# Eleven expert steps instead of twelve, in another order, with the row fills and four conditioning units moved

## The chip, the core and the metric

The kernel runs on one core of a Trainium2 chip. The metric is the device time of one execution in microseconds (us). The core has TensorE (PE in the profile; its weight loads are PEld), VectorE (DVE), ScalarE (ACT), GpSimd (POOL) and SyncE (SP), each with its own instruction stream, and 16 DMA engines, which serve the transfers that SP, POOL and ACT issue. Engines wait for each other on semaphores, all written by hand.

## The reference

Two token groups (512 prompt tokens, 32 sample tokens; 544 together, width 1024) go through two layers. Layer 0 mixes by pooling, layer 1 by attention over shared keys and values. Each mixer is followed by a grouped mixture of 16 experts:

```python
def _moe(h, w_router, b_router, w_gate, w_up, w_down):
    ...   # scores, best group of 4 experts, the 2 best experts in it, their weights: combine
    for e in range(N_EXPERTS):
        act = jax.nn.silu(h @ w_gate[e]) * (h @ w_up[e])
        term = combine[..., e:e + 1] * (act @ w_down[e])
        y = term if y is None else y + term
    return y
```

and every norm is modulated by a shift, a scale and a gate, which come from a conditioning vector:

```python
def _adaln(c, w, b, n):
    return jnp.split(jax.nn.silu(c) @ w + b, n, axis=-1)
```

Each of the 544 tokens picks 2 experts, so 1088 rows go through the experts of a layer. Everything is float32. One expert has three matrices of 2 MB (gate, up, down).

## The kernel before

**Order of the stages.** Conditioning and pooling mixer (0 to 125 us), routing, expert stage of layer 0 (179 to 484), gather and combination, the projections to keys, values and queries (518 to 740), attention, output projection, routing, expert stage of layer 1 (1029 to 1317), gather, combination and output.

**Experts in places and steps.** The tokens' rows are sorted by expert into the DRAM table `xs_d` (a scatter by POOL, line 677). A step of TensorE works on 128 rows. The 16 experts are handed to 16 places by their row counts. `PATTERN` (line 56) says how places are laid into steps. `B`: one place of 128 rows, one step. `P`: two places of 64 rows, one step. The third kind is a triple over two steps: 96 rows of a first expert beside 32 of a middle one, then the middle one's other rows beside a third expert. `LANES[n]` lists what step n holds (place, first row, rows, offset), `PLACE_CAP` the capacity of a place, `PLACE_STEP` the step that uses it last, `PLACE_ROW` where its results go in the table `ys_d`. Experts 0 and 1 always get places 0 and 1, since their weights are fetched before the routing is known. An expert with more rows than its place holds gets further passes of up to 128 rows at the end of the stage (`n_ov`, TensorE lines 969 to 1000), with their weights loaded one after the other.

**Inside a step** (TensorE, `experts`, line 927 on): up product of step n (line 898), the token rows of step n + 1 turned (line 890), first half of gate product n + 1, the activations of n turned (line 923), second half of gate n + 1, down product n. A product is 8 slices of 512 columns (line 898); with two experts in a step each slice is made of pieces of 64 or 32 rows, each against its own expert's weights.

**Weights.** The ring in SBUF has six slots of 2 MB: two for gate (0, 1), two for up (2, 3), two for down (4, 5). Place q uses slot q % 2 of each kind, so its loads can be issued only when place q - 2 has been used by that product. SP issues them in one fixed order of turns (gate 0; then up n, gate n + 1, down n for each step n); a turn issues a load for each place whose predecessor was last used in step n. All these loads are line 436.

**Tokens.** POOL reads the rows of step n + 2 from `xs_d` (line 686) once those of step n are turned, and stores the 128 result rows of step n into `ys_d` (line 707). In layer 0, before its last two steps, it also issues three fills (line 700), which write 1280 rows of `ys_d` that no step writes (10 x 128 rows of 4 KB, 5.2 MB), so that the gather reads defined numbers. Behind the stage it gathers two rows per token (line 724).

**Conditioning units.** The 14336 columns of all shifts, scales and gates are 28 units of 2 MB weights (SP) and 16 matmuls (line 807); four make a group, which VectorE adds to its bias (`stage_ada`, line 1614), ACT stores to DRAM (`store_ada`, line 1275) and POOL spreads to all partitions (`load_ab`, lines 655 to 659). `EARLY = 20` units run before the experts of layer 0 through the ring. The other 8 run between the projection's products (line 1079), behind those listed in `ADA_AFTER`, through one buffer, `ada_late`.

## Time and profile before

| | us |
|---|---|
| time before, median of 3 runs (1346.20 to 1351.35) | 1348.87 |
| the profiled execution | 1353.39 |
| its span, first to last instruction | 1351.5 |
| TensorE busy (81% of the span) | 1095.9 |
| VectorE / ScalarE / POOL busy | 408.2 / 234.0 / 188.7 |
| DMA traffic | 359.68 MB, 266 GB/s in the mean |

Times in rows are us from the start of the span. A TensorE piece "x32" counts 32 matmul records; a float32 product of 8 slices shows as 16 of them when it is not divided. In the view of one source line, the last line gives the time from a transfer's issue to its landing. "Issue" in the chain is time for which the profile shows no other cause; TensorE's waits for weights show as that.

### The profile page before, as it was taken

How to read it: one execution, taken by the hardware profiler on the slowest of the kernel's cores; microseconds unless marked ns; L12 is line 12 of the kernel's file. 1: busy time of each engine (PE TensorE's matmuls, PEld its weight loads, DVE VectorE, ACT ScalarE, POOL GpSimd, SP SyncE). 2: the span in 40 equal slices, each digit the busy share in tenths (PEclk: the TensorE clock that was granted, in tenths of full speed). 3: DMA queues.
4: the chain of work that ended last, by engine and by line, in shares of the span. 5: the costliest groups of instructions: out<-in, count | busy, mean ns of one | idle time of the engine just before them, and what ended most of it. 6: DMA issues, size and time to landing. Idle time of an engine off the chain costs nothing.

```text
span 1351.5 us, 13239 instructions
## 1 busy us (share of the span) xinstructions
PE 1095.9 (81%) x5104; PEld 516.6 (38%) x5104; DVE 408.2 (30%) x876; ACT 234.0 (17%) x491; POOL 188.7 (14%) x329
## 2 busy tenths in 40 slices
PE   3898289999989627999997798679827999998990
PEld 0455144443323213444454344444413434433330
DVE  3645710101001038255116565332562010010005
ACT  2121010010000023111112565211200100010011
POOL 6100210000000030000011863220021000000003
PEclk8897689999989767999999799889958999999995
DMA  9999878998989883555442400955136799899955
GB/s 361 391 416 388 329 241 325 426 368 355 372 338 420 318 303 102 202 188 190 154 156 70 115 1 1 284 143 228 57 151 218 290 422 380 346 389 343 423 226 214
DMA packets 53532, 359.68 MB, mean 266 GB/s; under 512 B 7187, under 2 KB 7683, under 8 KB 34428
## 3 DMA queue, kind: packets, MB, share of 16 engines
q1 hardware_dynamic: 32512, 285.79, 53.8%
q0 software_dynamic: 19424, 72.53, 15.8%
q8 instruction: 42, 0.69, 0.2%
q10 hardware_dynamic: 1532, 0.49, 0.2%
q14 instruction: 22, 0.18, 0.0%
HBM read 330.26 MB, written 34.29 MB: 270 GB/s over the span
## 4 chain that ended last, share of the span: by engine, by line
PE 71%; DVE 10%; DMA 7%; issue 5%; POOL 4%; ACT 2%; SPq 0%; ACTq 0%; POOLq 0%; DVEq 0%
PE pb L898 37%; PE pb L1079 15%; PE pb L807 3%; DMA ring<-in_ada_w_dram 2%; POOL ring L771 2%; PE pb L890 2%; PE pb L837 2%; PE pb L1028 1%; PE pb L1176 1%; PE pb L1233 1%; POOL xs_d L677 1%; DVE h L1856 1%; DMA mod<-in_cache_k_dram 1%; PE pb L1013 1%; PE pb L923 1%
## 5 line engine op out<-in xcount | busy, mean ns | idle before, releaser
L898 PE MATMUL pb<-ring,h 128*32 128x512 f32 (+2 forms) x1344 | 348.4, 610 | 30.2 <-DVE h L1856 23.8
L1079 PE MATMUL pb<-ring,hT_raw 128*128 128x512 f32 x512 | 226.7, 600 | 1.3 <-DVE hT_raw L1667 0.8
L898 PEld LDWEIGHTS pb<-ring,h 128*32 128x32 f32 (+2 forms) x1344 | 128.6, 146 | 215.8 <-issue 214.6
L898 PE MATMUL pb<-ring,hT_raw 128*32 128x512 f32 (+2 forms) x672 | 172.1, 601 | 14.1 <-issue 12.6
L1079 PEld LDWEIGHTS pb<-ring,hT_raw 128*128 128x128 f32 x512 | 96.9, 192 | 118.0 <-issue 116.4
L1870 DVE COPY hT_raw<-pb 128x512 f32<-128x512 f32 x24 | 16.6, 692 | 364.0 <-PE pb L898 364.0
L898 PEld LDWEIGHTS pb<-ring,hT_raw 128*32 128x32 f32 (+2 forms) x672 | 64.0, 146 | 118.6 <-issue 116.8
L707 POOL DMA_DIRECT2D ys_d<-hT_raw x24 | 13.0, 544 | 548.0 <-DVE hT_raw L1870 548.0
L807 PE MATMUL pb<-ring,cT 128*32 128x512 f32 x448 | 60.5, 668 | 21.2 <-DMA ring<-in_ada_w_dram 21.2
L1864 DVE TENSOR_TENSOR h<-pb,h 128x512 f32<-128x512 f32 x24 | 16.6, 692 | 177.8 <-PE pb L898 177.8
L1370 ACT ACTIVATE h<-pb 128x512 f32<-128x512 f32 x24 | 14.3, 597 | 291.8 <-PE pb L890 291.8
L837 PE MATMUL pb<-ident,h 128*128 128x128 f32 (+1 forms) x160 | 28.0, 326 | 43.5 <-DVE h L1662 33.9
L771 POOL TENSOR_TENSOR ring<-gainb,ring 128x128 f32<-128x128 f32 (+3 forms) x64 | 53.4, 864 | 19.8 <-DVE mx L2049 19.7
L837 PEld LDWEIGHTS pb<-ident,h 128*128 128x128 f32 (+1 forms) x160 | 23.3, 200 | 54.1 <-DVE h L1662 35.7
L1386 ACT ACTIVATE hT_raw<-pb 128x512 f32<-128x512 f32 x24 | 14.3, 597 | 165.7 <-PE pb L898 165.7
L954 PE MATMUL pb<-x,ident 128*128 128x512 f32 x16 | 12.9, 980 | 36.2 <-DVE stage L1614 18.5
L1523 ACT ACTIVATE ring<-ring,mx 128x128 f32<-128x128 f32 (+3 forms) x64 | 35.4, 554 | 24.4 <-DVE mx L2049 24.4
L1152 PE MATMUL pb<-h,hT_raw 64*128 64x128 f32 (+3 forms) x128 | 32.3, 521 | 6.5 <-DVE mx L2049 6.0
L1382 ACT ACTIVATE hT_raw<-pb 128x512 f32<-128x512 f32 x24 | 14.3, 597 | 133.4 <-PE pb L923 133.4
L807 PEld LDWEIGHTS pb<-ring,cT 128*32 128x32 f32 x448 | 13.9, 117 | 60.2 <-issue 44.1
L1287 ACT ACTIVATE h<-x 128x1024 f32<-128x1024 f32 (+1 forms) x20 | 21.0, 1050 | 84.7 <-DVE x L1683 62.8
L738 POOL DMA_DIRECT2D ring<-f_d x8 | 7.1, 894 | 193.8 <-PE pb L1083 193.8
(329 smaller groups left out, 1111.7 us busy)
## 6 DMA issues: line engine op xcount, KB each, us to landing
ring<-in_w_up_dram SPq DMA_DIRECT2D x32, 2048.0 KB, 12.2
ring<-in_w_down_dram SPq DMA_DIRECT2D x32, 2048.0 KB, 12.0
ring<-in_w_gate_dram SPq DMA_DIRECT2D x32, 2048.0 KB, 10.6
ring<-in_ada_w_dram SPq DMA_DIRECT2D x24, 2048.0 KB, 10.1
ys_d<-hT_raw POOLq DMA_DIRECT2D x24, 512.0 KB, 10.9
ring<-in_kv_ada_w_dram SPq DMA_DIRECT2D x4, 2048.0 KB, 9.9
ring<-in_w_kvf_dram SPq DMA_DIRECT2D x4, 2048.0 KB, 13.5
h<-xs_d POOLq DMA_DIRECT2D x14, 512.0 KB, 8.3
```

Of the source, the lines that this page charges most:

```text
L771: g.tensor_tensor(nfm[s][b], maskp[:, SEQ - w:SEQ], nfb[:, 2 * j + s, 0:b + 1, :].rearrange("p t k -> p (t k)"), ALU.subtract).then_inc(at ...
L807: last = T.matmul(bank[32 * j:32 * j + 32, :], cT[:, 2 * u + k, :], w[:, k, j, :], start=(u == 0 and k == 0), stop=(u == 3 and k == 1), ti ...
L837: last = T.transpose(pb[2 + b][:, c * P:c * P + rows[t]], half_cols(src, t, 4 * b + c), ident[0:rows[t], 0:rows[t]])
L890: last = T.transpose(pb[half][:, c * P:(c + 1) * P], xg[:, par, 4 * half + c:D:KC], ident[:, :])
L898: last = T.matmul(bank[c0:c0 + c, :], lhs[:, c0:c0 + c], w[:, cols], start=start, stop=stop, tile_position=(0, c0))
L1079: last = T.matmul(bank[:, :], hT[:, k, col[t]:col[t] + P], w[:, k * 512:(k + 1) * 512], start=(k == 0), stop=(k == KC - 1))
L1152: last = T.matmul(pb[2 * (m % 2) + s][:, 0:w], qT[q, j, b * P:(b + 1) * P], kT[q, j, 0:w], start=True, stop=True)
L1287: A.activation(h[0:r, t, :], x[0:r, t, :], ACT.Square, accum_out=ssq[0:r, t:t + 1]).then_inc(squares, 1)
L1370: A.activation(xgT[:, g % 2, 0:4, :], pb[0][:, :].rearrange("p (c t) -> p c t", c=4), ACT.Copy).then_inc(E.xt_act, 1)
L1523: A.activation(S_sb[:, i, 0:w], S_sb[:, i, 0:w], ACT.Exp, bias=mx[:, i, 0:1], scale=-1.0, accum_out=rs[:, j % 2, TP * s + b, 0:1]).then_in ...
L1864: V.tensor_tensor(hact, pb[4][:, :], sg, ALU.mult).then_inc(E.hact, 1)
L1870: V.tensor_copy(ysb[:, g % 2, 512:1024], pb[6][:, :]).then_inc(E.ys_dve, 1)
```

## The change

Steps: the new pattern is B, triple, pair, B, triple, pair, triple, B: eleven steps. The middle expert of a triple now has 32 rows in the first step and 64 in the second, so its place has 96 rows, and the third has 64. The capacity of a place is looked up in a table (`place_cap`, 16 memsets on POOL) instead of derived from ranks. The fills move ahead of the dispatch of layer 0, behind a wait for the first up weights, which are now the last of the first six loads. `EARLY` goes from 20 to 16: conditioning units 16 to 19 (group 4, shift and scale of layer 1's first norm) run behind the experts, as do their staging and storing; the late units have two buffers, and the first is loaded as soon as the last down product is done. The gather buffers `yg` and a scratch row move to other parts of the ring.

```diff
-    PATTERN = "BBPBBBPBTPB"
+    PATTERN = "BSPBSPSB"
...
             LANES.append([(q, 0, 96, 0), (q + 1, 96, 32, 0)])
-            LANES.append([(q + 1, 0, 32, 32), (q + 2, 32, 96, 0)])
-            PLACE_CAP += [96, HALF, 96]
-            PLACE_ROW += [n * P, n * P + 96, (n + 1) * P + 32]
+            LANES.append([(q + 1, 0, HALF, 32), (q + 2, HALF, HALF, 0)])
+            PLACE_CAP += [96, 96, HALF]
+            PLACE_ROW += [n * P, n * P + 96, (n + 1) * P + HALF]
...
-    EARLY = 20
-    ADA_AFTER = (1, 3, 6, 8, 11, 13, 16, 18)
+    EARLY = 16
+    ADA_AFTER = (0, 1, 2, 3, 5, 6, 7, 8, 11, 13, 16, 18)
     ada_slot = [n % 6 for n in range(EARLY)]
+    late_buf = [0, 1] * 4 + [1] * 4
...
-        ada_late = rf[:, 13312:17408]
+        ada_late = [rf[:, 17408:21504], rf[:, 13312:17408]]
...
             def late_unit(n):
+                b = late_buf[n - EARLY]
                 if n == EARLY:
-                    sp.wait_ge(combined, NT)
+                    sp.wait_ge(E.down, 2 * NSTEP)
+                elif n == EARLY + 1:
+                    sp.wait_ge(combined, NT - 1)
                 else:
-                    sp.wait_ge(unit_used, n)
...
-                order = ["u0", "u1", "d0", "d1", "g0", "g1"] if layer == 0 else ["u0", "d0", "u1", "d1", "g0", "g1"]
+                order = ["d0", "d1", "g0", "g1", "u0", "u1"] if layer == 0 else ["u0", "d0", "u1", "d1", "g0", "g1"]
...
                 if layer == 0:
+                    sp.wait_ge(E.up, NSTEP)
                     for u in range(2):
-                        sp.wait_ge(E.gate, PLACE_STEP[NE - 2 + u] + 1)
                         load(u, proj_src[u])
...
+            def fill_rows():
+
+                for slot in range(2, 4):
+                    pool.wait_ge(slot_loaded[slot], 16 * (before0[slot] + 1))
+                for j in range(0, NOV, TP):
+                    m = min(TP, NOV - j) * P
+                    g.dma_start(ys_d[(NSTEP + j) * P:(NSTEP + j) * P + m, :], x_prompt[0, 0:m, :]).then_inc(rows_filled, 16)
...
                 for n in range(NSTEP):
-                    if layer == 0 and n == NSTEP - 2:
-                        for j in range(0, NOV, TP):
-                            m = min(TP, NOV - j) * P
-                            g.dma_start(ys_d[(NSTEP + j) * P:(NSTEP + j) * P + m, :], x_prompt[0, 0:m, :]).then_inc(rows_filled, 16)
...
+            fill_rows()
             dispatch(0)
...
             ada(3, [3])
-            ada(4, [0, 1])
             pe.wait_ge(consts, 1)
             pe.wait_ge(small_loaded, SMALL)
             route(0)
-            ada(4, [2, 3])
             ranks(0)
```

**TensorE, the start of an expert stage (layer 0).** A product of one expert shows as pieces of 128 rows (`128x512`), of a pair as `64x512`, of 32-row pieces as `32x512`. Before, from step 0's second half on:

```order
L890 MATMUL pb<-ident,h 128x128 x8
L898 MATMUL pb<-ring,h 128x512 x4
L923 MATMUL pb<-ident,h 128x128 x4
L898 MATMUL pb<-ring,h 128x512 x4
L898 MATMUL pb<-ring,hT_raw 128x512 x8
L898 MATMUL pb<-ring,h 128x512 x8
L890 MATMUL pb<-ident,h 128x128 x8
L898 MATMUL pb<-ring,h 64x512 x8
L923 MATMUL pb<-ident,h 128x128 x4
L898 MATMUL pb<-ring,h 64x512 x8
```

The same place in the changed kernel:

```order
L905 MATMUL pb<-ident,h 128x128 x8
L913 MATMUL pb<-ring,h 32x512 x16
L938 MATMUL pb<-ident,h 128x128 x4
L913 MATMUL pb<-ring,h 32x512 x16
L913 MATMUL pb<-ring,hT_raw 128x512 x8
L913 MATMUL pb<-ring,h 32x512 x32
L905 MATMUL pb<-ident,h 128x128 x8
L913 MATMUL pb<-ring,h 64x512 x8
L938 MATMUL pb<-ident,h 128x128 x4
L913 MATMUL pb<-ring,h 64x512 x8
```

Step 1 was one expert and is now the first half of a triple; step 2 was a pair and is now its second half.

**SP, expert weights in the densest part of the stage.** Before, round the triple and the last pair (places 13, 14, 15):

```order
L436 DMA ring<-in_w_gate_dram 128x4096
L436 DMA ring<-in_w_down_dram 128x4096
L436 DMA ring<-in_w_up_dram 128x4096 x2
L500 TENSOR_LOAD tabi
L500 ISA x2
L436 ISA
L436 DMA ring<-in_w_gate_dram 128x4096
L436 DMA ring<-in_w_down_dram 128x4096 x2
L436 DMA ring<-in_w_up_dram 128x4096
```

In the changed kernel, places 4 to 8 (the gate load ahead of these rows is place 6's):

```order
L437 DMA ring<-in_w_gate_dram 128x4096
L437 DMA ring<-in_w_down_dram 128x4096 x2
L437 DMA ring<-in_w_up_dram 128x4096 x2
L504 TENSOR_LOAD tabi
L504 ISA x2
L437 ISA
L437 DMA ring<-in_w_gate_dram 128x4096
L437 DMA ring<-in_w_down_dram 128x4096 x2
L437 DMA ring<-in_w_up_dram 128x4096
```

A step that sets two places free stood beside steps that set one free; now two such steps follow each other.

**TensorE, behind the experts of layer 0.** Line 837 (852) turns a tile, line 1079 (1092) is a projection product, line 807 (822) a conditioning unit. Before:

```order
L837 MATMUL pb<-ident,h 128x128 x16
L1079 MATMUL pb<-ring,hT_raw 128x512 x8
L837 MATMUL pb<-ident,h 128x128 x8
L1079 MATMUL pb<-ring,hT_raw 128x512 x8
L807 MATMUL pb<-ring,cT 32x512 x8
L837 MATMUL pb<-ident,h 128x128 x8
L1079 MATMUL pb<-ring,hT_raw 128x512 x8
```

Changed:

```order
L852 MATMUL pb<-ident,h 128x128 x16
L1092 MATMUL pb<-ring,hT_raw 128x512 x8
L822 MATMUL pb<-ring,cT 32x512 x8
L852 MATMUL pb<-ident,h 128x128 x8
L1092 MATMUL pb<-ring,hT_raw 128x512 x8
L822 MATMUL pb<-ring,cT 32x512 x8
L852 MATMUL pb<-ident,h 128x128 x8
L1092 MATMUL pb<-ring,hT_raw 128x512 x8
L822 MATMUL pb<-ring,cT 32x512 x8
```

Four more units stand between the products; the 40 matmuls of units 15 to 19 ahead of and behind the routing are down to the 8 of unit 15.

## Rows read from the trace of the kernel before

**Rows 1.** The page, chain that ended last: share of the span by line.
```profile
PE pb L898 37%; PE pb L1079 15%; PE pb L807 3%; DMA ring<-in_ada_w_dram 2%; POOL ring L771 2%; PE pb L890 2%; PE pb L837 2%; PE pb L1028 1%; PE pb L1176 1%; PE pb L1233 1%; POOL xs_d L677 1%; DVE h L1856 1%; DMA mod<-in_cache_k_dram 1%; PE pb L1013 1%; PE pb L923 1%
```

**Rows 2.** The chain in order of time, both expert stages: start us, us, what.
```profile
179.25 13.97 PE pb L898 x32
...
445.61 12.64 issue
458.25 9.21 PE pb L898 x32
...
476.84 7.12 PE pb L898 x16
...
1028.60 13.97 PE pb L898 x32
...
1224.11 2.88 issue
1226.99 8.77 PE pb L898 x64
...
1309.92 7.12 PE pb L898 x16
```

**Rows 3.** Timeline of TensorE, layer 0: first gate halves of steps 4 to 8.
```profile
266.01 3.67 PE L898 MATMUL pb<-ring,h 128*128 128x512 f32 x8 [0.98 <-DVE h L1856]
...
289.19 3.67 PE L898 MATMUL pb<-ring,h 128*128 128x512 f32 x8 [0.99 <-DVE h L1856]
...
312.37 3.65 PE L898 MATMUL pb<-ring,h 128*64 128x512 f32 x16 [0.99 <-DVE h L1856]
...
359.96 3.64 PE L898 MATMUL pb<-ring,h 128*32 128x512 f32 x32 [0.99 <-DVE h L1856]
```

**Rows 4.** Line 436 (weight loads): one load alone at 1035.9, then four at 909.
```profile
DMA to landing us min/median/max: 7.4/7.4/7.4
...
L436 SPq DMA_DIRECT2D ring<-in_w_up_dram x2: 347/364/382, 909.1 to 910.0; - x2
L436 SPq DMA_DIRECT2D ring<-in_w_down_dram x2: 378/502/625, 909.5 to 910.5; - x2
...
DMA to landing us min/median/max: 8.8/15.5/22.1
```

**Rows 5.** SP timeline at 226, then line 436 at 257, layer 0.
```profile
226.54 1.45 SPq L436 DMA_DIRECT2D ring<-in_w_gate_dram  x2
...
L436 SPq DMA_DIRECT2D ring<-in_w_down_dram x2: 333/356/380, 257.1 to 257.6; - x2
...
DMA to landing us min/median/max: 10.0/12.9/15.7
```

**Rows 6.** SP timeline at 1169, then line 436 at 1200, layer 1.
```profile
1169.67 1.43 SPq L436 DMA_DIRECT2D ring<-in_w_gate_dram  x2
...
L436 SPq DMA_DIRECT2D ring<-in_w_down_dram x2: 333/491/649, 1200.3 to 1200.7; - x2
...
DMA to landing us min/median/max: 14.5/17.9/21.3
```

**Rows 7.** Line 436 at 121 us; POOL's timeline at 156 us; line 700 (fills).
```profile
L436 SPq DMA_DIRECT2D ring<-in_w_up_dram x1: 341/341/341, 121.2 to 121.2; - x1
...
DMA to landing us min/median/max: 12.0/12.0/12.0
...
156.59 1.15 POOL L677 DMA_INDIRECT xs_d<-h,posi  x1 [34.47 <-DVE posi L1790]
...
DMA to landing us min/median/max: 17.7/24.7/28.8
```

**Rows 8.** Timeline of TensorE behind layer 0's experts: the first late conditioning unit.
```profile
534.75 1.92 PE L807 MATMUL pb<-ring,cT 128*32 128x512 f32 x16 [0.58 <-DMA ring<-in_ada_w_dram]
```

**Rows 9.** Line 707 (result rows): the last store of layer 0, then of layer 1.
```profile
DMA to landing us min/median/max: 4.9/4.9/4.9
...
DMA to landing us min/median/max: 2.9/2.9/2.9
```

More of the change, by code:

```diff
@@ L273, in bass_yoco_stream_step @@
         slot_loaded = [sem(f"slot{i}_loaded") for i in range(6)]
-        late_loaded = sem("late_loaded")
+        late_loaded = [sem(f"late{i}_loaded") for i in range(2)]
         unit_used = sem("unit_used")
@@ L534, in _ @@
             experts(0)
-            late_units = iter(range(EARLY, NADA))
-            late_unit(next(late_units))
+            late_unit(EARLY)
+            late_unit(EARLY + 1)
             for c in range(4 * NT + 1):
@@ L802, in ada @@
                     else:
[L803 to L804 removed]
+                        b = late_buf[n - EARLY]
+                        pe.wait_ge(late_loaded[b], 16 * late_buf[:n - EARLY + 1].count(b))
+                        w = ada_late[b].rearrange("p (k j n) -> p k j n", k=2, j=4)
                     for k in range(2):
```

44 lines of the change are left out of this document (23 added, 21 removed).

## The prediction

> **What bounds the kernel now.** The chain of waits comes first: the expert products on TensorE (line 898) are 37% of it, the projections' (line 1079) 15% [rows 1]. Two stretches matter, the expert stages of the two layers. From the first gate product to the last down product, layer 0 takes from 179.25 to 476.84 + 7.12 = 483.96, that is 304.7 us, and layer 1 from 1028.60 to 1309.92 + 7.12 = 1317.04, that is 288.4 us [rows 2]. Both run the same twelve steps; the 16.3 us between them are mainly the 12.64 us before 458.25 and the slow 9.21 us piece behind it (a 64-wide product of that length takes 7.1), which layer 1 doesn't have: in layer 0 the three fill transfers of line 700 are issued near its end, and the last lands 28.8 us after issue [rows 2, 7]. So in layer 1 TensorE is the bound, with one wait of 2.88 us that ends at 1226.99, behind which a piece takes 8.77 us where 7.1 is usual; the slow piece of layer 0 stands behind a wait too [rows 2]. Without both, twelve steps are 288.4 - 2.9 - 1.7 = 283.8 us of TensorE work. A step with one expert has a period of 289.19 - 266.01 = 23.2 us; the two periods round a pair of experts are 359.96 - 312.37 = 47.6, so a pair adds 1.2 us [rows 3].
>
> The next resource is the load queue, and the rows to see are those of line 436. A weight load (2 MB) with nothing beside it lands 7.4 us after its issue [rows 4]. Four issued within 1.4 us land from 8.8 to 22.1 us after issue: 909.1 + 8.8 = 917.9 and 910.5 + 22.1 = 932.6, three more loads in 14.7 us, 4.9 us each [rows 4]. In the expert stage the token rows (xs_d in, ys_d out) share the engines. In layer 0, among steps of one and two experts, a pair is called for at 226.54 and its first load lands 7.4 later, 233.9; the seventh load behind it lands at 257.6 + 15.7 = 273.3: 5.6 us each [rows 5]. In layer 1, round the triple, the same count goes from 1169.67 + 7.4 = 1177.1 to 1200.7 + 21.3 = 1222.0: 6.4 us each [rows 6].
>
> **What the change does to the expert steps.** Twelve steps (7 of one expert, 5 of two) become eleven (3 of one, 8 of two); a triple is two steps that each hold two experts. On TensorE that is 4 x 23.2 less and 3 x (23.2 + 1.0) more: 20.2 us less per layer, 263.6 us of work. Of the 1.0 I take the pair's 1.2 and a little less for triples, whose pieces of 32 columns run side by side.
>
> The 42 loads of a layer stay (14 experts, three slots each; the first two experts are there already), and each is issued only when the place two before it has been used. Before, the loads that a step sets free are 1,1,2,1,1,1,2,1,1,2,1 experts; now 1,1,2,2,1,1,2,2,1,1. Count what must land between the end of a gate product and a later product, in the queue's order. From the end of gate 2 to down 3 there are two periods (48 us) and nine loads (gates 4 and 5, down 3, ups 4 and 5, gates 6 and 7, downs 4 and 5). From the end of gate 6 to down 8 there are three periods (72 us) and fourteen loads. The same count works for the kernel before: from gate 6 to up 8 (its first triple step) nine loads; the first was issued at 1169.67, TensorE went on at 1226.99, so 57.3 us = 7.4 + 8 x 6.24, with 54.4 us of work in it and the 2.88 us wait left [rows 2, 6]. The token traffic is per step: there 3.75 loads went with a step, so (6.24 - 4.9) x 3.75 = 5.0 us of it per step. In the new clusters 4.5 to 4.7 loads go with a step, so a load takes 4.9 + 5.0/4.6 = 6.0 us.
>
> - First cluster (pair after triple): 7.4 + 8 x 6.0 = 55.4, 7.4 us over 48. Followed on to up 5 (15 loads, 91.4 us against three periods and a product, 79) it is 12.4 at most, since a waiting TensorE also frees slots later and calls for loads later. I take 10.
> - Second cluster (triple, pair, triple): 7.4 + 13 x 6.0 = 85.4 against 72: 13.4.
>
> Together 23 us, the slow pieces behind the longer waits counted as covered by the same loads. At 5.6 us a load: 4.2 + 8.2 = 12. At 6.4: 18.0 (to up 5) + 18.6, and two slow pieces of 2 us that nothing covers: 41. I take 23, from the triple's row, which is the nearest, corrected for the density of its loads. So a layer's stage is 263.6 + 23 = 286.6 us. Layer 1: 286.6 - 288.4 = -1.8. **The step that is saved is nearly all given back as waits for weights.** Other waits: token rows are asked for two steps ahead and stay so.
>
> **The fills (line 700).** They leave the end of layer 0's stage, which then behaves like layer 1's: 286.6 - 304.7 = -18.1. In their new place they stand on POOL's queue ahead of the scatter, and wait for the first up weights. Those are the 22nd weight load in both orders; it was issued at 121.2 and landed 12.0 us later, 133 [rows 7]. Layer 0's first scatter goes out at 156.59, behind the routing on VectorE [rows 7]. In between are 23 us with no load, because four projection units are gone from the front; 5.2 MB at the rate of the loads (2.1 MB in 4.9 us) are 12.3 us, at the rate of the disturbed case (the last of three landed 28.8 us after issue, beside two weight loads and other rows) about 17 [rows 7]. Cost 0 either way; with the cover gone up to 16 us.
>
> **Four conditioning units behind the experts.** Units 16 to 19 were TensorE work beside the routing, which goes at VectorE's pace, so removing them gives 0 there: the first scatter waits for VectorE. Behind the experts TensorE runs without idle, so each adds its piece of 16 matmuls: 4 x 1.92 = 7.7 us [rows 8]. The first unit now loads during the gather, so the 0.58 us wait for it goes: -0.6 [rows 8]. Its load stands next to the last ys_d store, for which the whole gather waits. That store took 4.9 us beside one weight load in layer 0 and 2.9 us alone in layer 1 [rows 9]; with two loads (the second kvf load and the unit), the bounds are 0 and the 8 us of a store in the stage; I take +2.3. The condition rows for stage 3 are stored some 30 us later and read by VectorE behind its fifth copy; TensorE needs VectorE's next copy only two products of 7 us on, so I count 0. Sixteen more memsets on POOL at the start and one op fewer in the capacity chain: 0, both end before what waits for them. Sum here: +9.4.
>
> **Sum.** -1.8 - 18.1 + 9.4 = -10.5. The profiled execution took 1353.4 us (span 1351.5), 4.5 above the median of 1348.9; the same difference on the median is **1338 us**, 0.8% less.
>
> **Rivals.**
> - B, TensorE stays the bound (waits of 3 us per layer as now). Against: nine loads in 48 us would need 5.1 us each with tokens, and no busy row shows that. It gives -21.8 - 38.1 + 9.4 = -50.5: 1298.
> - C, the load queue is slower than 6.0 us per load: rows of 96 and 32 partitions are half of the new steps' token traffic, and the triple's rows are the slow ones (6.4). Then 263.6 + 41 = 304.6 per layer: +16.2 - 0.1 + 9.4 = +25.5: 1374, slower. It decides from the point where waits reach 28 us a layer, some 6.2 us per load, which is close.
> - D, the fills are not hidden or the middle costs more: up to +16, so 1338 to 1354, for the most part within the band of no change.
> - E, an expert has more rows than its place. Counting the reference's own inputs, no expert has: in layer 0 the 64-row places get 64, 61, 60, ... rows and the 96-row ones 94 to 65; in layer 1 the largest are 123, 114, 96 for 128 and 91 for 96. One such pass is three loads in a row and five products' time, about 45 us (17 + 28): 1383.
>
> The Trainium skill, DMA: Bandwidth & Descriptors, section Where 436 GB/s comes from, states that for transfers between HBM and SBUF the HBM side binds, at some 358 GB/s per core; a 2.1 MB load is then an estimated 5.9 us. By that rule the clusters' loads would take an estimated 7.0 us each, the waits 52 us a layer and the kernel 1396 us. This case's rows show three loads in 14.7 us, 428 GB/s [rows 4], and speak against it; I give it 1 in 100, as a part of C.
>
> **How the numbers follow.** A measurement here tells about 0.5% (6.7 us) from no change. Forecast 0.53 (1326 to 1350; 0.42 of it faster, 0.11 same), B 0.12 (faster), C 0.19 (slower), D 0.12 (0.01 faster, 0.11 same), E 0.04 (slower). Faster 0.55, same 0.22, slower 0.23. The waits' bounds of 12 and 41 us a layer give 1316 and 1374; holding 8 in 10, the range is 1318 to 1364.
>
> **What would show it.** In the new profile: eleven steps; each expert stage 280 to 293 us, alike in both layers; waits of 5 us and more ahead of down 3, and several of 2 to 4 us round steps 7 to 9; TensorE busy 20 us less per stage; no long wait at the end of layer 0's stage; fills landed before the first scatter; twelve unit pieces behind the experts. Stages of 267 us would prove B, over 298 C. I would be wrong in mechanism if the waits were for token rows or for VectorE.

## The result and the profile after

Before: 1351.32 us (median of 20 runs, 1345.62 to 1355.60). After: 1345.74 us (20 runs, 1338.67 to 1351.59). The ratio is 0.9962, with an interval of 0.9944 to 0.9979: 0.4% faster, where 0.8% was forecast (1338), and inside the band of 0.5% that the forecast called no change. The profiled execution of the changed kernel took 1343.0 us (span 1341.5), 10.4 less than the profiled one of before; the prediction's sum was -10.5. So the pair of profiles agrees with the forecast and the medians don't. That is the question of this study.

Stretches of the changed kernel, cut at the first and last expert product of each layer. The columns are the stretch, its length, the busy time of each engine, TensorE's granted clock (1.00 is 2.4 GHz, 0.50 is 1.2), the DMA engines' share and GB/s.

```profile
0.00:181.00 181.00, 111.81 (x622) 59.85 (x623) 92.42 (x215) 33.52 (x64) 46.52 (x148) 0.76 0.89 345
181.00:467.60 286.60, 256.25 (x1324) 98.27 (x1324) 21.44 (x31) 25.17 (x44) 13.79 (x26) 0.98 0.93 356
467.60:1020.80 553.20, 435.32 (x2196) 225.38 (x2195) 249.85 (x575) 139.98 (x328) 107.40 (x136) 0.89 0.45 159
1020.80:1307.30 286.50, 256.38 (x1324) 98.57 (x1324) 21.44 (x31) 25.08 (x44) 13.87 (x26) 0.98 0.88 343
```

The same view of the profiled execution of before:

```profile
0.00:179.20 179.20, 117.44 (x686) 63.40 (x686) 93.30 (x217) 33.42 (x64) 42.44 (x128) 0.81 0.93 366
179.20:483.90 304.70, 276.10 (x1144) 114.29 (x1144) 23.53 (x34) 27.53 (x48) 15.33 (x29) 0.97 0.92 358
483.90:1028.60 544.70, 429.56 (x2131) 225.19 (x2131) 248.94 (x575) 139.98 (x328) 106.95 (x135) 0.88 0.42 144
1028.60:1317.00 288.40, 272.79 (x1144) 113.71 (x1144) 23.52 (x34) 27.38 (x48) 13.84 (x26) 0.99 0.88 344
```

Both expert stages now last 286.6 us, as forecast. In layer 1 TensorE is busy 16.4 us less (272.79 to 256.38) and idle 14.5 us more (15.6 to 30.1): the work that is saved comes back as waits. The chain of waits in order of time, layer 1, against [rows 2]:

```profile
1118.44 5.46 issue
1123.89 15.81 PE pb L913 x48
...
1156.53 1.73 issue
...
1200.73 20.09 DMA ring<-in_w_gate_dram
1220.91 3.64 PE pb L913 x32
...
1228.81 4.23 issue
1233.04 8.78 PE pb L913 x32
```

The page's shares by line, against [rows 1]: the expert products fall from 37 to 30%, and weight loads appear behind them, which before were not among the 15 largest lines.

```profile
PE pb L913 30%; PE pb L1092 17%; DMA ring<-in_w_gate_dram 4%; DMA ring<-in_ada_w_dram 4%; DMA ring<-in_w_down_dram 3%; PE pb L822 3%; POOL ring L785 2%; PE pb L852 2%; PE pb L1043 1%; PE pb L905 1%; DMA mod<-in_cache_k_dram 1%; PE pb L1189 1%; PE pb L1246 1%; PE pb L1096 1%; PE pb L938 1%
```

The longest wait stands ahead of down 3. Timeline of TensorE, then the source line of the weight loads (line 437, before line 436) at the time at which down 3's weights are issued:

```profile
1123.89 8.74 PE L913 MATMUL pb<-ring,hT_raw 128*64 128x512 f32 x32 [7.42 <-issue]
1132.57 7.13 PE L913 MATMUL pb<-ring,h 128*128 128x512 f32 x16
```

```profile
L437 SPq DMA_DIRECT2D ring<-in_w_down_dram x2: 333/356/380, 1099.5 to 1099.9; - x2
...
  PE pb L913: 7.4, 1
...
DMA to landing us min/median/max: 18.9/21.4/23.9
```

The second load lands at 1099.9 + 23.9 = 1123.8, and the product starts at 1123.89. It is the ninth load counted from the gate load issued at 1068.8:

```profile
L437 SPq DMA_DIRECT2D ring<-in_w_gate_dram x1: 333/333/333, 1068.8 to 1068.8; - x1
...
DMA to landing us min/median/max: 7.5/7.5/7.5
```

That one lands at 1076.3; 1123.8 - 1076.3 = 47.5 for eight loads, **5.9 us each**. In the second cluster the gates' first load is issued at 1175.6 and lands after 8.2; the eleventh, an up load issued at 1217.8, lands 25.0 later, at 1242.8: 59.0 for ten, 5.9 again. The forecast took 6.0.

```profile
L437 SPq DMA_DIRECT2D ring<-in_w_up_dram x2: 333/358/382, 1217.4 to 1217.8; - x2
...
DMA to landing us min/median/max: 20.5/22.7/25.0
```

The product behind a wait takes 8.74 and the next one 7.13. TensorE had been idle since 1116.5; from 1120.4 to 1127.2 its granted clock is 0.50, the lower of its two levels (1.2 GHz), and behind that it is 1.00 again (2.4 GHz):

```profile
1120.40:1127.20 6.80, 3.31 (x8) 1.14 (x10) 0.00 (x0) 0.00 (x0) 0.00 (x0) 0.50 1.01 429
1127.20:1139.00 11.80, 11.80 (x41) 4.68 (x38) 0.69 (x1) 1.09 (x2) 1.60 (x3) 1.00 1.00 423
```

### The profile page after: what moved, and what is told of

Read it like the earlier page. It is cut to its first block, busy times and chain, and to the rows that moved or that the text cites. A ratio compares the mean times of both kernels' runs of the same rounds, so it can differ in the third digit from the quotient of the medians.

```text
span 1341.5 us, 13961 instructions
## 1 busy us (share of the span) xinstructions
PE 1059.8 (79%) x5464; PEld 482.1 (36%) x5464; DVE 404.2 (30%) x868; ACT 229.5 (17%) x483; POOL 191.6 (14%) x347
## 4 chain that ended last, share of the span: by engine, by line
PE 65%; DMA 14%; DVE 9%; issue 5%; POOL 4%; ACT 2%; SPq 0%; ACTq 0%; POOLq 0%; DVEq 0%
PE pb L913 30%; PE pb L1092 17%; DMA ring<-in_w_gate_dram 4%; DMA ring<-in_ada_w_dram 4%; DMA ring<-in_w_down_dram 3%; PE pb L822 3%; POOL ring L785 2%; PE pb L852 2%; PE pb L1043 1%; PE pb L905 1%; DMA mod<-in_cache_k_dram 1%; PE pb L1189 1%; PE pb L1246 1%; PE pb L1096 1%; PE pb L938 1%
## 5 line engine op out<-in xcount | busy, mean ns | idle before, releaser
L913 PE MATMUL pb<-ring,h 128*32 128x512 f32 (+2 forms) x1600 | 319.0, 600 | 35.6 <-DVE h L1867 18.8
L913 PEld LDWEIGHTS pb<-ring,h 128*32 128x32 f32 (+2 forms) x1600 | 109.3, 131 | 214.3 <-issue 212.3
L913 PE MATMUL pb<-ring,hT_raw 128*32 128x512 f32 (+2 forms) x800 | 162.4, 612 | 25.1 <-issue 24.2
L913 PEld LDWEIGHTS pb<-ring,hT_raw 128*32 128x32 f32 (+2 forms) x800 | 55.6, 134 | 129.2 <-issue 128.3
L822 PE MATMUL pb<-ring,cT 128*32 128x512 f32 x448 | 63.2, 690 | 21.4 <-DMA ring<-in_ada_w_dram 21.4
L969 PE MATMUL pb<-x,ident 128*128 128x512 f32 x16 | 11.8, 908 | 35.5 <-DVE tabi L1858 35.5
L1536 ACT ACTIVATE ring<-ring,mx 128x128 f32<-128x128 f32 (+3 forms) x64 | 35.4, 554 | 24.3 <-DVE mx L2060 24.3
L1672 DVE SCALAR_TENSOR_TENSOR h<-x,rstd,mod 128x1024 f32<-128x1024 f32 (+1 forms) x25 | 32.0, 1281 | 0.7
## 6 DMA issues: line engine op xcount, KB each, us to landing
ys_d<-hT_raw POOLq DMA_DIRECT2D x22, 512.0 KB, 10.5
```

The lines of the kernel that those rows point to most:

```text
L822: last = T.matmul(bank[32 * j:32 * j + 32, :], cT[:, 2 * u + k, :], w[:, k, j, :], start=(u == 0 and k == 0), stop=(u == 3 and k == 1), ti ...
L913: last = T.matmul(bank[c0:c0 + c, :], lhs[:, c0:c0 + c], w[:, cols], start=start, stop=stop, tile_position=(0, c0))
L1536: A.activation(S_sb[:, i, 0:w], S_sb[:, i, 0:w], ACT.Exp, bias=mx[:, i, 0:1], scale=-1.0, accum_out=rs[:, j % 2, TP * s + b, 0:1]).then_in ...
L1672: V.scalar_tensor_tensor(out=h[0:r, t, :], in0=x[0:r, t, :], scalar=rstd[0:r, t:t + 1], in1=mod[0:r, 0, s, :], op0=ALU.mult, op1=ALU.mult) ...
```

## Experiments

The theory at the outset, **Q**: the load queue binds the new clusters of steps and gives the saved step back; what is left of the gain is the fills. Each run names its own rival. Two profiles of one kernel differ by up to 6.4 us, and one part of them by up to 7, so a part that is read from a single profile is no closer than that unless other runs repeat it.

### The parts one by one

**Fills alone**: the kernel before, with only the new place of the fills.

```diff
-                    if layer == 0 and n == NSTEP - 2:
-                        for j in range(0, NOV, TP):
-                            ...
+            fill_rows()
             dispatch(0)
```

> The kernel before with one edit: the three fills stand ahead of the dispatch of layer 0. Theory Q (the fills alone took 16 us from layer 0's expert stage, the load queue takes the saved step back): stage 0 falls from 304.7 to about 288.5 us, equal to stage 1, and the time by 16 us, 1.2%, more than the whole change gave. Rival R (the gain in layer 0 comes from the eleven steps, the fills would only have moved their traffic): stage 0 above 297 us and less than 8 us gained.

Measured: 1344.05, ratio 0.9956 (0.9939 to 0.9972), a third of the 16 us that Q expected. Layer 0's stage falls to 289.96, as it should, but begins at 187.52: the front is 8.3 us longer. The waits of TensorE from 110 to 190 us, this kernel:

```profile
PE pb L959 <- DVE stage L1619: 18.5, 1, 18.5
PE pb L895 <- DMA h<-xs_d: 7.5, 1, 7.5
```

and the changed kernel:

```profile
PE pb L905 <- DMA h<-xs_d: 1.8, 1, 1.8
```

The reason is in the loads of this kernel: the down load at 133.9 lands after 24.6 us, and the first scatter of rows, 3.5 us in both other kernels, after 11.8.

```profile
L436 SPq DMA_DIRECT2D ring<-in_w_down_dram x1: 328/328/328, 133.9 to 133.9; - x1
...
DMA to landing us min/median/max: 24.6/24.6/24.6
...
L436 SPq DMA_DIRECT2D ring<-in_w_gate_dram x1: 328/328/328, 158.5 to 158.5; - x1
...
DMA to landing us min/median/max: 11.9/11.9/11.9
```

When the fills start (134.5), the two down loads are out and the two gate loads have still to go. In this stretch SP issues a load only when the one two before it has landed. The fills hold back the second down load, which lands at 158.5 (144.2 before), and so the second gate load goes out at 158.5 (144.6 before) and lands at 170.4. The fills themselves are down at 158.3. So it is mainly the displaced weight load that the scatters meet, of which the first is issued at 156.9; the last, issued at 168.5, still takes 10.8, and the first rows are read back at 180.9 where it was 173.2 before. In the changed kernel the last of the six loads lands at 133.5, the fills start only then and land after 9.6 to 16.7 us, and nothing is left beside the first scatter at 158.4. The Trainium skill, DMA: Bandwidth & Descriptors, section Queues, rings and completion order, says that each DMA engine serves its queues in turn, packet by packet; by that rule POOL's scatter shares the engines with SP's load, and its 11.8 us against 3.5 with no load beside it agree.

A rival stays open. The whole change also puts the up weights last among the six loads, so that the fills wait for all six; this run and the two others with the fills moved and the units in front keep them first. So they do not tell apart what the units cost and what the order of the loads costs. Against the order alone speaks that before, with the units in front, the sixth load lands at 155.2, 1.4 us ahead of the first scatter, so fills behind it would have met the scatters; no run has tried it.

**Eleven steps alone**: the kernel before with `PATTERN = "BSPBSPSB"` and what goes with it (triples of 96, 96 and 64 rows, capacity from `place_cap`); fills and units stay.

```diff
-    PATTERN = "BBPBBBPBTPB"
+    PATTERN = "BSPBSPSB"
```

> The kernel before with the eleven steps alone (new pattern, lanes and capacity table; fills and conditioning units stay). Theory Q: both stages as long as before within 3 us (stage 1 286.6 against 288.4 us), since waits for weights of some 23 us a layer replace the step; the total between -5 and 0 us, as the fills still fall into a busy load queue at the end of layer 0. Rival R (the step is saved and the loss of the change lies in the moved units): -20 us a layer, stage 1 near 268 us.

Measured: 1343.63, ratio 0.9960 (0.9938 to 0.9982). Stages 294.67 and 288.01, with the waits of the changed kernel (7.29 and 7.42 ahead of down 3). In layer 0 5.95 us of wait for w_up remain at the stage's end, where the fills still lie; before, the wait there was 12.64.

So each of these two parts alone (0.9956, 0.9960) is as fast as the whole change (0.9962).

**Without a third of the loads**: the changed kernel without the up weights of places 2 to 15; their products use the first two experts' matrices, so its results are not the reference's.

```diff
-                    for q in range(NE - 2):
+                    for q in range(NE - 2 if kind != "u" else 0):
```

> The changed kernel without the up weights of places 2 to 15 (14 of the 42 loads of a layer are left out; those up products use the first two experts' matrices, so their results differ). Theory Q: no waits for weights are left and each stage takes TensorE's own 263.6 us, 23 us less than 286.6, 46 us less in all. Rival R3 (TensorE needs more for eleven steps than 263.6 us, and the loads hide behind it): stages over 275 us.

Measured: 1319.62, ratio 0.9791 (0.9757 to 0.9826). Stages 274.29 and 274.55: 12 us a layer go with the loads, about half of the 23 that Q expected, so loads account for that much at least. Two waits of 3.9 to 4.9 us a layer stay, where none was expected; without them a stage is some 266 us, near the forecast's 263.6 of work, and that leaves little to the rival. Timeline of TensorE, and the line of the loads it waits for:

```profile
1106.47 1.45 PE L913 MATMUL pb<-ring,hT_raw 128*64 128x512 f32 x4 [4.07 <-issue]
```

```profile
DMA to landing us min/median/max: 12.2/16.1/20.0
```

The two down loads were issued at 1085.9 and 1086.4. The first lands at 1098.1, the second 8.3 us later, at 1106.4, while two reads of token rows, issued at 1088.4 and 1089.6, land after 16.4 and 16.6 us. So down 3 is late for a reason of its own too: its second load is issued only 16 us before it is needed (1102.4), when its slot comes free, and the two loads share the engines with the rows. That Q left out.

**The same eleven steps in another order**, which breaks up both clusters:

```diff
-    PATTERN = "BSPBSPSB"
+    PATTERN = "BPSBSSBP"
```

> The changed kernel with the same eleven steps in another order, B, pair, triple, B, triple, triple, B, pair, so that fewer steps that set two places free follow each other. Theory Q: by the count of loads against periods (6.0 us a load) the waits fall from 23 to about 10 us a layer, each stage from 286.6 to about 273 us, the time by 25 us to some 1320 us. Rival R2 (the waits are due to steps with two experts as such, or to a mean rate of 42 loads per stage, not to their order): stages stay within 4 us of 286.6 us.

Measured: **1323.60, ratio 0.9816 (0.9783 to 0.9848)**, 22 us under the changed kernel. Work and bytes are the same; both stages last 275.8 us.

```profile
182.70:458.50 275.80, 254.31 (x1324) 97.33 (x1324) 21.45 (x31) 25.10 (x44) 13.80 (x26) 0.99 0.96 371
1008.40:1284.20 275.80, 254.32 (x1324) 97.26 (x1324) 21.45 (x31) 25.13 (x44) 13.79 (x26) 0.99 0.91 356
```

TensorE is busy 2 us less than in the changed kernel (clock 0.99 where it was 0.98) and idle 21.5 where it was 30.3 and 30.1. Its long waits in layer 0 are 2.77, 3.12, 2.63 and 1.37, as Q expected (10 us). The engines carry 371 GB/s in layer 0's stage against 356. Q holds: it is the density of loads in the clusters that costs, not their number.

### How the parts hang together

**Steps and fills, the units left in front**: the two edits above together, `EARLY = 20` as before.

> Before with the eleven steps and with the row fills ahead of the first dispatch; the conditioning units stay in front, as before. It is the changed kernel without its conditioning part. Theory F (two parts of the change hang together): with the units in front, the ring's loads still hold SP's queue when the fills go out, as in the run with the fills alone (line 436 landed after 21 to 25 us there, the first row loads came 7.5 us late and the first stage began at 187.5 us); so the first stage begins near 187 to 188, lasts 286.6, the middle 544, the second stage 286.6: span 1339, median about 1341. Rival (as the prediction had it, fills in front cost nothing by themselves): the first stage begins at 179 to 181, span about 1331, median 1333.

Measured: 1346.41, ratio 0.9970 (0.9948 to 0.9992). The first stage begins at 189.54 with a wait of 8.0 for `h<-xs_d`, as theory F has it; the middle lasts 541.00, the stages 289.25 and 288.33. The median is 5 us above F's 1341 and far over the rival's 1333. So the conditioning part, with the order of the loads, buys 8 us in front, by clearing the queue for the fills, and pays for that with 12 to 14 in the middle. By the medians (1346.41 and 1345.74) it is worth nothing either way.

### Why the medians moved only half

**TensorE kept busy in front** (identity products where the four units' products had been, twice four):

```diff
             ada(3, [3])
+            for n in range(4):
+                T.matmul(pb[7][:, :], ident[:, :], x[:, 0, 0:512], start=True, stop=True)
```

> The changed kernel with four identity products of 512 columns at each of the two places in front where the conditioning group's products stood before (behind the last mixed products, and behind the routing product); the results are not used. Theory K (TensorE's clock in front): without work there the granted clock is lower from 137 to 175 us where before it was so from 149; with the products back the narrow product takes 2.05 us and not 3.2, the selection 1.2 and not 2.1, the stage begins at 179.2 and not 181.0, and the median falls by 2 to 4 us against the changed kernel, with a mean clock of 0.90 to 0.905. Rival (the front is set by VectorE and GpSimd, or the median's distance has nothing to do with the clock in front): the beginning of the stage stays at 181, the median within 1 us of the changed kernel.

Measured: 1346.34, ratio 0.9962 (0.9946 to 0.9979): nothing. The narrow product (line 874) takes 2.05 where the changed kernel's first profile had 3.21, but it does so in that kernel's second and third profile too, without the added products. The stage begins at 181.73, and the mixer's last products had started 2.6 us later in this execution. In front the rival holds.

**Each kernel's profile taken again.** Nothing is changed in them.

> The changed kernel unchanged, for the profile of another execution. The changed kernel's twenty executions spread from 1338.7 to 1351.6 us with mean clocks of 0.909 to 0.897, about 1 us per 0.001. Theory K: an execution of 1347 us or more (clock 0.898) shows the same long waits in both stages as the one of 1343 (idle 30 us in each), and more time at the lower clock, 7 us or more above 267. Rival V (the queue's landing times vary): the waits ahead of down 3 and round steps 7 to 9 are longer by 5 us together, the lower stretches as before. Should this execution be one of about 1341, K expects under 260 us at the lower clock with the same waits.

> The kernel before, unchanged, for the profile of another execution. Theory K2 (the pair of profiled executions overstated the gain: the one of before was 2.1 us above its median at a clock of 0.907 where its median clock is 0.911, the one of the changed kernel 2.7 us below its own at 0.901 where its median is 0.899): an execution near 1350 with clock 0.911 or more has 6 to 15 us less at the lower clock than the 253 us of the other, the same two waits in the first stage (3.3 and 12.6 us), and its missing microseconds in several parts. Rival: one part alone, the first stage (304.7) or the middle (544.7), differs by 2 us or more and the others by under 0.5: then a term of the sum was read off an outlier of that part.

> The changed kernel, a third execution with a profile. By what the first two and its neighbours showed: beginning 180 to 182.5, stages 286.3 to 288.5, middle 553 to 554.5, tail 34.1; idle time in the stages 30 to 31 us again. Against the prediction's own sum (179.2, 286.6, 554.1, 286.6, 34.5).

> The kernel before, a third execution with a profile. The two so far differ by 6.3 us: first stage 304.7 and 302.0, middle 544.7 and 540.4, everything else alike within 0.4. If a median execution lies between (1350.3 to 1351.3), the first stage is 302 to 304.7, the middle 540.4 to 544.7, the beginning 179.2 to 181.4, the second stage 288.4 to 288.8.

Measured medians: 1347.50 and 1346.58 for the changed kernel (ratios 0.9975, 0.9957 to 0.9993, and 0.9972, 0.9951 to 0.9992), 1353.05 and 1351.25 for before (1.0022, 0.9996 to 1.0049, and 1.0013, 0.9992 to 1.0033). The profiled executions by part, in us:

| | before | mean | changed | mean | measured | forecast |
|---|---|---|---|---|---|---|
| front | 179.2, 179.4, 180.1 | 179.6 | 181.0, 182.2, 181.3 | 181.5 | +1.9 | 0 |
| stage, layer 0 | 304.7, 302.0, 304.0 | 303.5 | 286.6, 287.4, 287.0 | 287.0 | -16.5 | -18.1 |
| middle | 544.7, 540.4, 537.8 | 540.9 | 553.2, 554.4, 555.0 | 554.2 | +13.2 | +9.4 |
| stage, layer 1 | 288.4, 288.6, 289.0 | 288.7 | 286.6, 288.5, 288.5 | 287.9 | -0.8 | -1.8 |
| tail | 34.5, 34.8, 34.3 | 34.5 | 34.2, 34.0, 34.3 | 34.2 | -0.3 | 0 |
| span | 1351.5, 1345.2, 1345.1 | 1347.3 | 1341.5, 1346.6, 1346.1 | 1344.7 | -2.5 | -10.5 |

The first and the third execution of before differ by 6.4 us; their middles differ by 6.9. The middle in the second and in the third:

```profile
481.40:1021.80 540.40, 423.59 (x2131) 221.80 (x2131) 248.94 (x575) 140.04 (x328) 106.68 (x135) 0.90 0.41 145
```

```profile
484.10:1021.80 537.70, 421.27 (x2130) 220.96 (x2130) 249.21 (x575) 139.95 (x328) 107.20 (x135) 0.90 0.42 146
```

As many instructions as in the first, VectorE busy as long, but TensorE busy 6 to 8 us less, at a granted clock of 0.90 where it was 0.88. The first execution, on which the prediction stood, was long in just this part. The waits of the changed kernel's stages repeat (idle 30.3, 30.9, 31.1 in layer 0). Rival V, varying landings, falls, and K fits: an estimated 275 us at the lower clock in the second execution against 266 in the first, from span and mean clock. The third middles fall outside what was expected of them (555.0 for up to 554.5, and 537.8 for at least 540.4). Of before, the second differs in the middle (-4.3) and in the first stage (-2.7), so neither the rival (one part alone) nor K2's size fits: by the same estimate there are 251 us at the lower clock in the first and 221 in the second, 30 less where K2 had 6 to 15.

Three profiles are few. The second and third of before, 1347.05 and 1346.96, lie 6.0 and 4.3 us under the medians of their own runs, so the mean of three, -2.5, says too little against the medians' -5.6. The other runs help, since most leave the middle as it is. With the units in front it lasts 537.8 to 544.7 in seven profiles, 541.9 in the mean; with the units behind, and the first one's load where the change puts it, 549.8 to 555.0 in eight, 553.0 in the mean. That is 11.1 us: 6.8 of TensorE's work and 4.3 of idle time. In front, ten profiles with the change's front lie between 178.0 and 182.7, mean 180.6, and four with the old one between 179.3 and 181.4, mean 180.0.

**Work put into the long wait** (six identity products ahead of down 3):

```diff
+                    if n == 3:
+                        for _ in range(6):
+                            T.matmul(pb[7][:, :], ident[:, :], x[:, 0, 0:512], start=True, stop=True)
                     pe_down(g, units(D_SLOT, n))
```

> The changed kernel with six identity products of 512 columns (5.5 us of TensorE at full clock; the results are not used) ahead of down 3 in both layers, where TensorE waits 7.2 to 7.6 us for w_down and where a lower stretch of 6.8 to 10.2 us follows (280.8, 1120.4 us). It tests a step of the prediction: that the lower-clock pieces which new waits bring lie under the load queue's time and cost nothing. Theory N (they cost nothing: what TensorE loses at the lower clock it would have waited for loads in steps 7 to 9): the lower stretches at 280 and 1120 are gone, the waits of 2 to 4.6 us round steps 7 to 9 together longer by what was won, both stages still 286 to 288 us, median within 1 us of the changed kernel's 1345.7 to 1347.5. Theory K (they cost): both stages 1.5 to 3 us shorter (284 to 285.5), median 1341 to 1344.

Measured: 1346.53, ratio 0.9971 (0.9953 to 0.9990). Timeline of TensorE in layer 1:

```profile
1115.09 5.31 PE L985 MATMUL pb<-x,ident 128*128 128x512 f32 x12
1122.66 8.78 PE L913 MATMUL pb<-ring,hT_raw 128*64 128x512 f32 x32 [2.26 <-issue]
```

The wait falls from 7.42 to 2.26, and the stage of layer 1 stays at 286.4 us: 5.3 us of TensorE work cost nothing there, so what down 3 waits for, its weights, sets that time. The slow product behind it stays too (8.78), so the edit did not take the lower clock away, and what the clock costs there was not told apart. Layer 0's stage lasted 291.8 in this execution, which neither theory expected. A run without these products, the one with the unit behind the gathers below, has 291.5 there as well, so it need not be their doing; by the median the kernel is no slower.

**The store that the gather waits for.** In the changed kernel the last `ys_d` store lands after 8.4 us, before after 4.9 [rows 9], and the first normalised tile comes 28.9 us behind the last expert product, before 25.6. Source line of the stores and timeline of TensorE, changed kernel:

```profile
  POOL ring L737: 8.9, 1
...
DMA to landing us min/median/max: 8.4/8.4/8.4
```

```profile
496.50 1.97 PE L852 MATMUL pb<-ident,h 128*128 128x128 f32 x8 [28.89 <-DVE h L1675]
```

First the unit's load was put behind the store, then, in another kernel, behind the gathers:

```diff
                 if n == EARLY:
                     sp.wait_ge(E.down, 2 * NSTEP)
+                    for par in range(2):
+                        sp.wait_ge(y_stored[par], 16 * ((NSTEP + 1 - par) // 2))
```

```diff
                 if n == EARLY:
-                    sp.wait_ge(E.down, 2 * NSTEP)
+                    for t in range(NT):
+                        sp.wait_ge(yg_loaded[t], 32)
```

> The changed kernel with one wait more: the first late unit's load (line 461) waits for the last stores of ys_d, which landed after 8.4 us beside it where before they landed after 4.9. Theory S (that load and the two proj loads of line 437 ahead of it share the DMA engines with the store that the combining gathers wait for): the last store lands after 5 to 6.5 us, the idle time ahead of the first normalised tile falls from 28.9 to 26 to 27, the middle is 550.5 to 552 (553.2 to 554.4 before this), the median 1343 to 1345. Rival: the store is held by the proj loads alone (they were issued 10 us ahead of it and land beside it), the landing stays over 7.5 us and the middle over 553; or the unit comes late behind its product, at over 514.4, and takes the gain back.

> The changed kernel with the first late unit's load behind all ten combining gathers of layer 0, and not beside the last store. With it behind the store alone the store landed after 6.4 us and not 8.4, but the first normalised tile still came 29.6 us after the last expert product. Theory G (the 2.1 MB of the first unit cost the chain of store and gathers 3 to 4 us wherever they lie in it): behind the gathers the idle time ahead of the first normalised tile falls to 24.5 to 26.5 us, as in the runs with the units in front, the middle is 549.5 to 552, the median 1341.5 to 1344.5. Rival (the two proj loads, 4.2 MB issued 10 us ahead of the store, cost it by themselves since this kernel issues them later than before did): the idle time stays at 28 to 30, the middle at 553 or more.

Behind the store: 1347.03, ratio 0.9975 (0.9952 to 0.9999). The store lands after 6.4, as S has it, but the unit's load now meets the first gather, which takes 8.0 (4.2 in the changed kernel); the tile comes after 29.6 and the middle lasts 558.0, so S falls. Behind the gathers: 1343.94, ratio 0.9944 (0.9924 to 0.9965), the middle 547.7; the interval overlaps the changed kernel's. The first gather behind the store, then the first tile behind the gathers:

```profile
L739 POOL DMA_INDIRECT ring<-ys_d,posi x1: 998/998/998, 476.4 to 476.4; - x1
...
DMA to landing us min/median/max: 8.0/8.0/8.0
```

```profile
498.31 1.97 PE L853 MATMUL pb<-ident,h 128*128 128x128 f32 x8 [26.89 <-DVE h L1676]
```

The load costs the first tile 2.0 to 2.9 us wherever it lies in the chain of store and gathers, less than G's 3 to 4. The best version below repeats both places: 29.67 behind the store, 26.79 behind the gathers. TensorE's idle time over the whole middle is 114.7 and 115.9 us in the two runs behind the gathers, and 117.9 to 119.9 in the eight with the load where the change puts it. Whether the median gains by it is not shown.

The tile is a further 1.3 us later than before, and the store takes 6.3 us here too. What is left beside it are the two projection loads. The change issues them some 9 us ahead of the last product's end, where their old place is 15 to 24 us ahead of it; in the four runs with the unit moved the second lands 7.8 to 8.2 us behind that end, and the store 7.6 to 7.8. With eleven steps, the units in front and the old place of these loads the store takes 2.9 and 3.8 us, and the tile comes after 24.1 and 24.3. That points to the later projection loads, as the rivals had it; no run moved them alone.

### The best version

The spread order (`PATTERN = "BPSBSSBP"`) was joined with each of the edits above in turn.

> The changed kernel with its eleven steps in the order pair, triple, pair, single, single, triple, pair in place of two clusters, and with the identity products in front. Theory K: 2 to 4 us under the run with that order alone (1323.6 us median): about 1320 to 1322, stages of 276 us, the first beginning at 179 to 181. Rival: 1323 to 1324, the beginning at 182 to 183 as without the products.

> The kernel of before with fills ahead of the dispatch and the eleven steps in the order pair, triple, pair, single, single, triple, pair; units in front as before. Theory F: first stage from 187.5 to 189.5, both stages 275.8, middle 541 (553 with the units behind the experts): span 1314 to 1316, median 1318 to 1321, 3 us under the spread order with the units behind. Rival: the middle's 541 came from the cluster's order alone, here it is over 546, and the median is 1325.

> The changed kernel with the spread order and the first late unit's load behind the last stores of ys_d. Theory S: middle 548 to 551, median 1320 to 1322, 2 us under the spread order alone (1323.6). Rival: as the spread order alone, 1323 to 1324.

> Both edits that helped: the changed kernel with the steps in the order pair, triple, pair, single, single, triple, pair, and with the first late unit's load behind the combining gathers. Stages 275.8 to 277, middle 547.5 to 552, beginning 180 to 182.5, tail 34.2: span 1316 to 1322, median 1319 to 1322, 2 to 4 us under the order alone (1323.6, ratio 0.9816). Rival: the gathers' gain (1343.9 against 1345.7 to 1347.5) was the spread between executions, and the median is 1323 to 1325 again.

| spread order with | us | ratio |
|---|---|---|
| nothing else | 1323.60 | 0.9816 (0.9783 to 0.9848) |
| identity products in front | 1323.23 | 0.9798 (0.9769 to 0.9827) |
| units in front, fills ahead | 1322.72 | 0.9794 (0.9746 to 0.9841) |
| first unit behind the store | 1323.82 | 0.9802 (0.9755 to 0.9848) |
| first unit behind the gathers | 1321.01 | 0.9791 (0.9755 to 0.9827) |

All five beat both kernels by the order, and among each other they are alike: their intervals overlap, and with 4 to 6 runs each no second edit is shown to help. For the identity products and for the store the rival (as the order alone) holds; with the units in front the median is 2 us over what F had. The run with the units in front began at 188.57 and had a middle of 544.13, the four with them behind began at 180.5 to 182.7 and had 549.9 to 554.5: the trade of 6 to 8 us against 6 to 10 once more. Lowest is the last, 2.1% under before.

## Why the prediction was right or wrong

**The mechanism held and sizes failed. The failing step is the term of the middle and its base: "Four conditioning units behind the experts ... Sum here: +9.4", put on a profiled execution that was taken as typical ("the same difference on the median is 1338 us").** It measured +13.2 by three executions of each kernel and +11.1 by all fifteen profiles whose middle does the same work. In it the part that was too small is the delay of the last store and of what follows it, "I take +2.3", with -0.6 for a wait that was to go: 1.7 us of idle time together. The store takes 8.4 and not 4.9, the first tile comes 3.3 later, and TensorE's idle time in the middle rises by 2.9 (three pairs) or 4.3 (all). The four unit pieces of 1.85 to 1.92 are 7.5, near the forecast's 7.7. TensorE's busy time rises by 10.3 in the three pairs, at granted clocks of 0.88, 0.90 and 0.90 before and 0.89 three times after, but only by 6.8 over all fifteen, so the 2.8 above the pieces are no cost of the change that the runs show. The pair of single profiles hid the miss: before's middle was 3.8 us above the mean of its three there, and the changed kernel's 1.0 below.

- **TensorE bound before, 23.2 us a step:** right. The stage's length in layer 1 repeats within 0.6 us.
- **20.2 us of work saved per layer:** 16.4 in busy time in layer 1, and 18.5 in the spread order, whose clock is 0.99 like before's. The rest is for the most part work at the lower clock behind the new waits (products of 8.7 us for 7.1), which the prediction counted among the waits' 23 us.
- **Loads of 6.0 us, 23 us of waits a layer, stage 286.6:** right in mechanism and size: 5.9 us a load, long waits of 7.4, 1.7, 2.3, 2.5 and 4.2 (18.1 together), stages 286.6, and 287.0 and 287.9 in the mean of three. The first wait stands ahead of down 3 as said; its slot's late release has a share in it that the count of loads lacked.
- **Fills -18.1:** -16.5 in the mean of three, the second largest miss. Before's stage in layer 0 was 1.2 above its mean in the execution used.
- **Fills hidden in front at cost 0, since the units are gone:** the cost was right. Without the conditioning part and the new order of the first loads the stage begins 7 to 9 us later (187.5, 189.5 and 188.6 against 180.6 in the mean), within the "up to 16 us" that the prediction gave for a lost cover; which of the two matters was not told apart.
- **Capacity chain, memsets, fewer products in front: 0.** +1.9 in the mean of three, +0.5 over all fourteen profiles. One and the same front lies between 178.0 and 182.7, so a cost of 1.9 is not shown. What moves it was not found; the mixer's last products already start between 115.4 and 118.7 in profiles of one kernel.
- **Rivals:** B (267 us a stage) and C (over 298) are out, E too. D is half true: the middle costs more, and the result lies in its range of 1338 to 1354. The rule for HBM transfers of the Trainium skill, weighed in the prediction (7.0 us a load), is out at 5.9. The Trainium skill, HBM Reference, says in its section Specifications (TRN2) that one core streaming alone gets about 425 GB/s, more than its share of 358; the 428 of [rows 4] agrees, and the 371 over a whole stage lies above that share too.

In sum the terms miss by 1.9 + 1.6 + 3.8 + 1.0 - 0.3 = 8.0 against the three profiles of each kernel, and by 4.9 against the medians of 20. With front and middle taken over all profiles they miss by 0.5 + 1.6 + 1.7 + 1.0 - 0.3 = 4.5, which puts the change at -6.0, next to the medians' -5.6. The base was off as well: the execution read stood 2.1 us above the median of 20 runs (1351.32), and not 4.5 above it, as three runs had it (1348.87). That the pair of profiles came out at -10.4 against a forecast of -10.5 was luck.

Large change, small effect: some 16 us go in layer 0, where the fills had lain on the last steps. The fills alone take 13.5 of them (303.5 to 290.0) and the eleven steps alone 8.8 (to 294.7); the two overlap. The saved step, 20 us of work a layer, comes back as waits and slow products for all but 1 us in layer 1. The units behind the experts take 11 to 13 us, and help to free the queue in front for the fills.

## What to carry to other kernels

When steps are packed more densely, count the loads that each step calls for and spread the dense steps, since an order of steps was worth 22 us at the same work and the same bytes, while the packing itself, in the stage that had no fills on it, brought 1 us. A transfer moved to an idle stretch must be weighed against what is queued there already: it holds that back, and the first small transfers behind it meet what was held back. And before a forecast of under 1% is read off one profile, look at the profile of a second execution: a part that is long in one of them is no base for a sum.

## What the runs showed of the chip

- One program's profiled executions differ by 6.4 us with the same waits. Over all its runs here the longer executions are as a rule those with the lower mean clock: the changed kernel ran from 1338.67 at 0.909 to 1351.59 at 0.897, before (its second profile's runs) from 1347.05 at 0.918 to 1356.30 at 0.905, some 0.7 to 1.1 us per 0.001. Which is cause and which effect no run shows.
- The changed kernel's median clock is 0.899, before's over its runs here 0.911. By the profiles nearly half of that lies in front (0.76 to 0.77 where it was 0.81 to 0.83), where TensorE has less to do and the routing waits for VectorE, and a third in layer 1's stage with its new waits (0.97 to 0.98 where it was 0.99). So two kernels can't be compared by their mean clock, only executions of one.
- A scatter of 3.5 us took 11.8 beside a 2 MB weight load. A 512 KB store took 2.9 us alone, 4.9 beside the last of the projection loads, 6.3 where that load landed later, and 8.4 with a 2 MB load more. A 2 MB load took 8.3 us beside two reads of token rows, where it takes 4.9 among its own kind.
